# A two-layer speech encoder on eight cores: the second mixer in column halves of the array and in an order of its own, with a new start

## The chip, the cores and the metric

The kernel runs on the eight cores of one Trainium2 chip. Each core has TensorE (PE; its weight loads are shown as PEld), VectorE (DVE), ScalarE (ACT), GpSimd (POOL) and SyncE (SP), which here only issues transfers. The metric is the device time of the slowest core in microseconds (us); smaller is better.

## The reference

Two layers of a Conformer-like trunk on 512 frames of 1024 channels, with 16 learned meta tokens in front. Cut to what matters:

```python
for i in range(DEPTH):                                    # DEPTH = 2
    h_res = h_res + 0.5 * swiglu(rms_norm(h_res, ...), ffn1_w_in[i], ffn1_w_out[i])
    h = rms_norm(h_res, mix_norm[i])
    proj = h @ w_in[i]                                    # [conv a | conv b | q | k | v | gates]
    y_a = conv_module(proj[..., :2048], ...)              # a*sigmoid(b), causal depthwise conv of 31 taps,
                                                          # LayerNorm, silu, @ conv_w_out
    q, k = rms_norm(q per head), rms_norm(k per head)     # 16 query heads, 4 key heads of 64
    y_b = window_sink_attention(q, k, v, sinks[i]) @ attn_w_out[i]
    merged = sigmoid(g_A) * y_a + sigmoid(g_B) * y_b
    h_res = h_res + merged @ w_out[i]
    h_res = h_res + 0.5 * swiglu(rms_norm(h_res, ...), ffn2_w_in[i], ffn2_w_out[i])
return h_res[:, N_META:]
```

Attention is by chunks of 64 frames: a chunk sees itself, the chunk before and the meta tokens. Everything is float32, the feed-forward inner width is 2816.

## The kernel before

**Tiling.** Each core computes 64 of the 512 frames. So that no core needs another's result, it also carries what these depend on: the chunk before (a halo), the one before that, and the meta tokens, 208 token columns in all. Channels lie on the 128 partitions, tokens are the columns. What later stages don't need is dropped: the first layer works on 208 and then 144 columns, and in the second layer's mixer only the core's own 64 columns matter (94 for the convolution's inputs, which need 30 frames of history, 144 for keys and values).

**Units.** All weights are read once, as 215 units in the list `UNITS`. A full unit is 16 blocks of 128 x 128 (1 MB), an output unit of the feed-forward 11 blocks. SP issues one load per unit, in the order of the list, into a ring of 10 slots (`SLOTS`, `SLOT_OF`, `UNIT_BEFORE`); a load waits until the unit that held the slot before has been used. An eleventh and a twelfth slot (`more_wts`) come in late, in the second mixer and at its end. Every engine walks the same list of units with its own program, and they meet at semaphores: `used` (TensorE is done with a unit), `taken` (its sums have left PSUM).

**Feed-forward stages** (`in`, `out`, `last`; four of them, two a layer). In the first, third in part, and the last, weights and operands are split into a high and a low part: ACT writes `whi` (L558, `split_hi`), DVE the rest `wlo` (L1139, `split_lo`), two units ahead (`AHEAD`), and TensorE multiplies both (L883, L885; L852 in the last stage, where tokens are stationary). The others use float32 products (L845, `products`), which the hardware does in two passes: one product gives two weight loads and two matmul records.

**Mixers.** A layer's mixer has 34 units: eight `glu` (convolution inputs a and b), one `k`, four `q`, one `v`, eight `gate`, and four each of `att`, `conv` and `merge`. Their order is written out by hand in `MIXER`, the same for both layers: four `glu`, `k`, two `glu`, the `q`, `v`, two `glu`, the gates, and the rest. Work of other kinds hangs on places in this order:

- the keys' square sums after `KEY_SUMS_AFTER` (`key_stat`, `key_root`, `key_norm`), the normalised keys' halves swapped by two transfers from ACT's queue after `KEYS_AFTER` (`kswap`, L806 and L807), the queries' sums between the two halves of `v` (`query_stat`, L986), where the first `scores` also stand;
- four (first layer: nine) attention batches in a pipeline over the following units: scores, then `turn` (transposes, L1037) one unit later, `mix_values` (L1054, L1061) two units later;
- the depthwise convolution: 31 taps on eight tiles. Four tiles are scaled on ACT (L701, `scale_taps`) and added on POOL (L482), four are done on DVE (L1202, `taps`). Each unit does a number of them, `SCALED_PER_STEP` on ACT and `TAPS_PER_STEP` on DVE;
- mean and variance of the LayerNorm after `MEAN_AFTER` and `VAR_AFTER` (`stat`, L960), and then `y` (L719) for the `conv` units.

In the second mixer the operands are narrower than 128 columns. The kernel before multiplies 128 columns all the same (`wide`, and buffers filled up on POOL at L536), and takes the results that it needs.

**Start.** SP loads the parameters (312 KB), x in two halves, then the units. ACT issues five small loads, writes the operands' high parts, splits unit 0, and squares x for the norm; DVE follows. TensorE begins when unit 0 is split whole.

Of the kernel before, what the change touches and what calls it, by code (L numbers as in the profile page):

```python
# [35 lines left out]
P = 128  # L36
# [35 lines left out]
R_NORM = 0  # L72
R_CB, R_LG, R_LB = 6, 8, 10
R_GATE = 12
# [4 lines left out]
BLOCKS = 16  # L79
HALF = KF // 2  # L80
# [26 lines left out]
def list_units():  # L107
# [19 lines left out]
    for l in range(DEPTH):  # L127
        feed_forward(2 * l)
        for kind, i in MIXER:
            add(kind, l, i)  # L130
        feed_forward(2 * l + 1)
# [93 lines left out]
def build(nc, x, params, qk_gain, sinks, key_mask, token_mask, full, halves_w, out):  # L225
    ctx = ExitStack()
    with ctx:
# [24 lines left out]
        prm, qk, gkq = sb("prm", [P, KD, ROWS]), sb("qk", [P, 2 * DEPTH]), sb("gkq", [P, DEPTH])  # L252
# [54 lines left out]
        x_in, par_in, small_in, fin_out = [sem(f"x_in{h}") for h in range(2)], sem("par_in"), sem("small_in"), sem("fin_out")  # L307
        used, taken = sem("used"), sem("taken")
        hi_done, lo_done, x_hi, hh_done, hs_ready = (sem(n) for n in ("hi_done", "lo_done", "x_hi", "hh_done",
                                                                     "hs_ready"))  # L310
        u_ready, widened = sem("u_ready"), sem("widened")
# [43 lines left out]
        def wide(c):  # L355

            return c if width(c) >= P else (c[1] - P, c[1])

        def bank(u, w, tiles=2):

            n = width(operand_cols(w) if w.kind in ("in", "out") else wide(operand_cols(w)))
            return po[:, GROUP_OF[u] % BANKS, 0:tiles * n].rearrange("p (t n) -> p t n", t=tiles)

        def results(u, w, tiles=2):

            c = operand_cols(w)
            a = c[0] - wide(c)[0] if w.kind in FROM_NORM else 0
            return bank(u, w, tiles)[:, :, a:a + width(c)]
# [13 lines left out]
        def gain(n, m):  # L382
            l, which = divmod(n, 3)
            c = R_NORM + which * DEPTH + l
            return prm[:, m, c:c + 1]
# [17 lines left out]
        def attention_steps(l, kind, i):  # L403

            if (kind, i) not in MIXER:
                return None, None, None
            n = MIXER.index((kind, i)) - FIRST_SCORES
# [16 lines left out]
        def _(sp):  # L424
            sp.dma_start(prm[:, :, :], params).then_inc(par_in, 16)
            for h in range(2):
                k = slice(h * KD // 2, (h + 1) * KD // 2)
                sp.dma_start(resid[:, k, :], x[:, k, :]).then_inc(x_in[h], 16)
            for u, w in enumerate(UNITS):
                before = UNIT_BEFORE[u]  # L430
                if u in MORE_FROM:
# [16 lines left out]
        def _(pool):  # L448
# [62 lines left out]
            for u, w in enumerate(UNITS):  # L511
# [34 lines left out]
        def _(act):  # L546
            func = nc.scalar.activation

            def split_hi(u):
# [8 lines left out]
                func(whi[:, s % SPLIT_SLOTS, 0:w.blocks, :], weights(u)[:, 0:w.blocks, :], ACT.Copy).then_inc(hi_done, 1)  # L558

# [163 lines left out]
            act.dma_start(qk[:, :], qk_gain).then_inc(small_in, 16)  # L723
            act.dma_start(sink[:, :], sinks).then_inc(small_in, 16)
            act.dma_start(kmask[0:1], key_mask).then_inc(small_in, 16)
            act.dma_start(kmask[HD:HD + 1], key_mask).then_inc(small_in, 16)
            act.dma_start(tmask[:, :], token_mask).then_inc(small_in, 16)
            act.wait_ge(const_done, CONSTS)
            act.wait_ge(par_in, 16)
            for m in range(KD):  # L730
                act.wait_ge(x_in[m * 2 // KD], 16)
                operand_hi(0, m)
            split_hi(0)
            for m in range(KD):
                squares(0, m)
# [3 lines left out]
            for u, w in enumerate(UNITS):  # L739
# [55 lines left out]
                if (kind, i) == KEY_SUMS_AFTER:  # L795
# [7 lines left out]
                if (kind, i) == KEYS_AFTER:  # L803
# [9 lines left out]
                if (kind, i) == QUERY_SUMS_AFTER:  # L813
# [7 lines left out]
                if kind in TAP_STEPS:  # L821
                    scale_taps(at, inputs, SCALED_PER_STEP)
# [14 lines left out]
        def _(pe):  # L837
            mm = nc.tensor.matmul

            def products(u, dst, blocks, operand, c, begin=True, last=True, before=None):  # L840

                for n, (b, k) in enumerate(blocks):
                    if before:
                        before(k)
                    ins = mm(dst, weights(u)[:, b, :], operand[:, k, c], start=begin and n == 0,  # L845
                             stop=last and n == len(blocks) - 1, skip_group_check=True)
# [19 lines left out]
            def wide_unit(u, w):  # L866

                s, i, n, c = SPLIT_OF[u] % SPLIT_SLOTS, w.i, norm_of(w), width(STAGE_COLS[w.at])
                pe.wait_ge(lo_done, SPLIT_OF[u] + 1)
# [7 lines left out]
                for t, b, k, operand, begin, last in tiles:  # L877
                    if i == 0 and w.kind == "in":
# [189 lines left out]
            pe.wait_ge(heads_done, 4)  # L1068
            for u, w in enumerate(UNITS):
# [9 lines left out]
                c, local, operand, before = wide(operand_cols(w)), None, xg, None  # L1079
# [430 lines left out]
```

## Time and profile before

| | |
|---|---|
| median of 3 runs | 849.0 us (848.17 to 849.23) |
| the profiled execution, its own time | 848.89 us |
| its span on the slowest core (first to last instruction) | 847.3 us (all cores: 843.4 to 847.3) |
| PE busy / PEld busy | 809.2 us (95%) / 781.4 us (92%) |
| DVE / ACT / POOL busy | 509.5 / 468.1 / 232.5 us |
| granted TensorE clock, mean | 0.993 |
| read from memory | 210.92 MB, 249 GB/s over the span |

Times in the rows are microseconds from the span's start; `x16` is a number of instructions, `[3.7 <-ACT ...]` idle time of the engine before them and what ended it. A matmul's end is modelled and overlaps the next one's start, so a unit's pace is read from starts and not from one instruction's length. DMA share is the mean busy share of the core's 16 DMA engines.

### The profile page before, as it was taken

The numbers are of one execution on the slowest core, as the hardware profiler recorded it, in microseconds if no ns is written. First come the engines' busy times: TensorE is split into PE (matmuls) and PEld (weight loads), VectorE is DVE, ScalarE is ACT, GpSimd is POOL, SyncE is SP. The second block draws the span as 40 slices with busy tenths as digits, with TensorE's granted clock in tenths as the row PEclk, the third lists the DMA queues.
The fourth block names the chain that finished last, engine by engine and source line by source line (L and its number), as shares of the span: only waits on it lengthen the run. The fifth ranks groups of instructions, "written<-read, shape, count | busy, mean of one in ns | idle before, by whom it ended". The sixth has DMA issues, their size and how long they took to land.

```text
span 847.3 us, 19078 instructions; the slowest of 8 cores (843.4 to 847.3 us)
## 1 busy us (share of the span) xinstructions
PE 809.2 (95%) x6222; PEld 781.4 (92%) x6222; DVE 509.5 (60%) x981; ACT 468.1 (55%) x978; POOL 232.5 (27%) x414
## 2 busy tenths in 40 slices
PE   1999999999989999999999999999999999998997
PEld 1999999999968898999999999999999889998975
DVE  2888877633835952478871278881116354258996
ACT  4665655414777843376651276651026773259994
POOL 2311111213675630121110111110014453015760
PEclk9999999999979999999999999999999999999999
DMA  8997455965724456899656999755999768999991
GB/s 262 343 341 271 140 170 190 317 208 202 249 109 168 184 200 212 270 314 299 210 182 195 312 344 342 231 185 171 309 346 343 254 209 278 330 305 325 342 347 34
DMA packets 33465, 212.78 MB, mean 251 GB/s; under 512 B 5076, under 2 KB 5464, under 8 KB 11992
## 3 DMA queue, kind: packets, MB, share of 16 engines
q1 hardware_dynamic: 32480, 211.16, 74.4%
q8 instruction: 52, 0.85, 0.4%
q10 hardware_dynamic: 888, 0.40, 0.2%
q14 instruction: 45, 0.37, 0.1%
HBM read 210.92 MB, written 0.26 MB: 249 GB/s over the span
## 4 chain that ended last, share of the span: by engine, by line
PE 82%; ACT 8%; DVE 4%; issue 4%; DMA 1%; ACTq 0%; POOLq 0%; SPq 0%; DVEq 0%; POOL 0%
PE po L845 31%; PE po L883 13%; PE pscore L883 9%; PE po L885 6%; ACT whi L558 5%; PE ptr L883 4%; PE pscore L885 4%; PE pscore L845 4%; PE ptr L845 2%; DVE wlo L1139 2%; PE ptr L885 2%; PE po L948 2%; DMA wts<-in_full 1%; ACT tapped L701 1%; ACT ev L569 1%
## 5 line engine op out<-in xcount | busy, mean ns | idle before, releaser
L1139 DVE TENSOR_TENSOR wlo<-wts,whi 128x2048 fp32r<-128x2048 f32 (+1 forms) x111 | 243.1, 2194 | 60.9 <-ACT whi L558 60.1
L558 ACT ACTIVATE whi<-wts 128x2048 fp32r<-128x2048 f32 (+1 forms) x111 | 203.4, 1835 | 54.0 <-PE po L845 27.8
L845 PE MATMUL po<-xg,wts 128*128 128x128 f32 (+3 forms) x1280 | 163.6, 288 | 0.0
L883 PE MATMUL po<-xw,whi 128*128 128x288 f32 (+1 forms) x536 | 145.3, 353 | 19.0 <-DVE wlo L1139 18.8
L845 PEld LDWEIGHTS po<-xg,wts 128*128 128x128 f32 x1280 | 160.1, 191 | 1.5 <-issue 0.2
L885 PE MATMUL po<-xw,wlo 128*128 128x144 f32 (+1 forms) x536 | 129.3, 241 | 0.0
L482 POOL TENSOR_TENSOR cv<-cv,tapped 128x174 f32<-128x174 f32 (+1 forms) x240 | 98.5, 447 | 93.1 <-ACT tapped L701 92.7
L883 PEld LDWEIGHTS po<-xw,whi 128*128 128x128 f32 x536 | 101.9, 190 | 19.4 <-issue 19.1
L885 PEld LDWEIGHTS po<-xw,wlo 128*128 128x128 f32 x536 | 103.6, 193 | 0.0
L883 PE MATMUL pscore<-xw,whi 128*128 128x288 f32 (+1 forms) x352 | 94.3, 349 | 1.8 <-DVE wlo L1139 1.4
L507 POOL TENSOR_TENSOR hf<-sg,gu 128x208 f32<-128x208 f32 (+1 forms) x44 | 58.1, 1321 | 112.7 <-ACT sg L613 112.7
L885 PE MATMUL pscore<-xw,wlo 128*128 128x144 f32 (+1 forms) x352 | 84.1, 239 | 0.0
L701 ACT ACTIVATE tapped<-ub,prm 128x174 f32<-128x174 f32 (+1 forms) x240 | 79.5, 388 | 5.6 <-POOL cv L482 2.0
L507 POOL TENSOR_TENSOR hp<-sg,gu 128x144 f32<-128x144 f32 x44 | 28.9, 657 | 146.7 <-ACT sg L613 146.7
L883 PEld LDWEIGHTS pscore<-xw,whi 128*128 128x128 f32 x352 | 66.2, 188 | 2.4 <-issue 2.3
L885 PEld LDWEIGHTS pscore<-xw,wlo 128*128 128x128 f32 x352 | 67.3, 191 | 0.0
L1202 DVE SCALAR_TENSOR_TENSOR pstat<-ub,prm,pstat 128x174 f32<-128x174 f32 (+1 forms) x232 | 61.3, 339 | 0.9 <-DVE pstat L1202 0.5
L469 POOL TENSOR_TENSOR acc<-acc,sq 128x144 f32<-128x144 f32 (+3 forms) x48 | 31.4, 655 | 107.3 <-ACT sq L580 103.6
L852 PE MATMUL pscore<-whi,xs 128*128 128x256 f32 x176 | 44.6, 291 | 3.6 <-DVE wlo L1139 2.0
L749 ACT ACTIVATE low<-po 128x144 f32<-128x144 f32 (+1 forms) x67 | 18.1, 306 | 51.6 <-PE po L885 36.6
L883 PE MATMUL ptr<-xw,whi 128*128 128x288 f32 (+1 forms) x168 | 45.9, 349 | 0.0
L580 ACT ACTIVATE sq<-resid 128x144 f32<-128x144 f32 (+2 forms) x48 | 14.9, 318 | 50.8 <-DVE resid L1312 39.2
(204 smaller groups left out, 1385.6 us busy)
## 6 DMA issues: line engine op xcount, KB each, us to landing
wts<-in_full SPq DMA_DIRECT2D x159, 1024.0 KB, 8.6
wts<-in_halves_w SPq DMA_DIRECT2D x48, 704.0 KB, 5.0
more_wts<-in_full SPq DMA_DIRECT2D x8, 1024.0 KB, 8.6
resid<-in_x SPq DMA_DIRECT2D x2, 416.0 KB, 7.0
prm<-in_params SPq DMA_DIRECT2D x1, 312.0 KB, 3.4
out<-resid SPq DMA_DIRECT2D x4, 64.0 KB, 1.9
kswap<-kn ACTq DMA_DIRECT2D x2, 104.0 KB, 6.2
kswap<-kn ACTq DMA_DIRECT2D x2, 72.0 KB, 10.0
```

Of the source, the lines that this page charges most:

```text
L469: tt(acc[:, 0:w], first if m == 1 else acc[:, 0:w], tile, ALU.add).then_inc(acc_done, 1)
L482: tt(cv[:, j, 0:w], cv[:, j, 0:w], tapped[:, n % TAPPED, 0:w], ALU.add).then_inc(tap_added, 1)
L507: tt(dst, sg[:, n % 2, 0:w], gu[:, n % 2, 1, 0:w], ALU.mult).then_inc(h_done, 1)
L558: func(whi[:, s % SPLIT_SLOTS, 0:w.blocks, :], weights(u)[:, 0:w.blocks, :], ACT.Copy).then_inc(hi_done, 1)
L701: func(tapped[:, n % TAPPED, 0:w], src, ACT.Identity, scale=scale).then_inc(tap_scaled, 1)
L749: ins = func(low[:, t, 0:n], wide_bank(u, t)[:, n:2 * n], ACT.Copy)
L845: ins = mm(dst, weights(u)[:, b, :], operand[:, k, c], start=begin and n == 0, stop=last and n == len(blocks) - 1, skip_group_check=True)
L852: ins = mm(dst, operand[:, k, 0:P], cut(wt[:, s % SPLIT_SLOTS, :, :]), start=begin and part == 0, stop=last and part == 1, skip_group_chec ...
L883: mm(dst[:, 0:2 * c], whi[:, s, b, :], operand[:, k, 0:2 * c], start=begin, stop=False, skip_group_check=True)
L885: ins = mm(dst[:, 0:c], wlo[:, s, b, :], operand[:, k, 0:c], start=False, stop=last, skip_group_check=True)
L1139: tt(wlo[:, s, 0:n, :], weights(u)[:, 0:n, :], whi[:, s, 0:n, :].bitcast(F32), ALU.subtract)\
L1202: tap_step[j] = step(stt(partial, src, scale, partial, ALU.mult, ALU.add))
```

## The change

The second mixer gets its own order (`MIXERS`): all `glu` first, then `k`, the `q`, `v`, and the rest as before. Its `glu`, `q`, `gate`, `att`, `conv` and `merge` products take only the columns that are needed (94 or 64) and are done in column halves of the array: for each block two products with 64 stationary columns, into partitions 0 to 63 and 64 to 127 of the same PSUM bank. The widening to 128 columns and its POOL memsets go. Taps per unit depend on layer and kind. In both layers the mean's sum moves to the last gate and the variance's to the second `att`.

The start changes too: the norms' gains (24 KB) become an array of their own, loaded first; x and unit 0 are loaded in alternating pieces (`FIRST_PARTS`) and split piece by piece; the other parameters and the small loads go to SP's queue ahead of the third unit; TensorE does nine products to no use (`WARM_UPS`) once the first half of x is there.

```diff
-R_NORM = 0
-R_CB, R_LG, R_LB = 6, 8, 10
-R_GATE = 12
+NORMS = 3 * DEPTH
+R_CB, R_LG, R_LB = 0, 2, 4
+R_GATE = 6
...
+NARROW = {(kind, DEPTH - 1) for kind in ("glu", "q", "gate", "att", "conv", "merge")}
+HALVES = (slice(0, P // 2), slice(P // 2, P))
+FIRST_PARTS = [slice(0, 4), slice(4, 8), slice(8, 16)]
+WARM_UPS = 9
...
-MIXER = ([("glu", i) for i in range(4)] + [("k", 0)] + [("glu", i) for i in range(4, 6)]
-         + [("q", i) for i in range(KD // 2)] + [("v", 0)] + [("glu", i) for i in range(6, KD)]
-         + [("gate", i) for i in range(KD)] + [(kind, i) for kind in ("att", "conv", "merge") for i in range(KD // 2)])
-KEY_SUMS_AFTER, KEYS_AFTER, QUERY_SUMS_AFTER = ("glu", 4), ("glu", 5), ("v", 0)
-FIRST_SCORES = MIXER.index(QUERY_SUMS_AFTER)
-CONV_AFTER, MEAN_AFTER, VAR_AFTER = ("gate", KD - 1), ("att", 0), ("att", 2)
-TAPS_PER_STEP, SCALED_PER_STEP = 10, 8
+BEHIND = [("gate", i) for i in range(KD)] + units_of(("att", KD // 2), ("conv", KD // 2), ("merge", KD // 2))
+GLU = units_of(("glu", KD))
+MIXERS = (GLU[:4] + [("k", 0)] + GLU[4:6] + units_of(("q", KD // 2), ("v", 1)) + GLU[6:] + BEHIND,
+          GLU + units_of(("k", 1), ("q", KD // 2), ("v", 1)) + BEHIND)
+KEY_SUMS_AFTER, KEYS_AFTER = (("glu", 4), ("q", 0)), (("glu", 5), ("q", 1))
+FIRST_SCORES = [m.index(("v", 0)) for m in MIXERS]
+CONV_AFTER, MEAN_AFTER, VAR_AFTER = ("gate", KD - 1), ("gate", KD - 1), ("att", 1)
+TAPS_PER_STEP = ({"glu": 10, "k": 10, "q": 8, "v": 10, "gate": 10}, {"glu": 7, "k": 12, "q": 6, "v": 22, "gate": 9})
+SCALED_PER_STEP = ({"glu": 8, "k": 8, "q": 6, "v": 10, "gate": 7}, {"glu": 7, "k": 12, "q": 5, "v": 12, "gate": 7})
...
-        def wide(c):
-
-            return c if width(c) >= P else (c[1] - P, c[1])
...
-            sp.dma_start(prm[:, :, :], params).then_inc(par_in, 16)
-            for h in range(2):
-                k = slice(h * KD // 2, (h + 1) * KD // 2)
-                sp.dma_start(resid[:, k, :], x[:, k, :]).then_inc(x_in[h], 16)
+            sp.dma_start(norm_rows[:, :, :], norm_gains).then_inc(norms_in, 16)
+            first = full[UNITS[0].source, :, :, :]
+            for n, b in enumerate(FIRST_PARTS):
+                if n < 2:
+                    k = slice(n * KD // 2, (n + 1) * KD // 2)
+                    sp.dma_start(resid[:, k, :], x[:, k, :]).then_inc(x_in[n], 16)
+                sp.dma_start(weights(0)[:, b, :], first[:, b, :]).then_inc(first_in[n], 16)
...
+                if u == AHEAD:
+                    sp.dma_start(qk[:, :], qk_gain).then_inc(small_in, 16)
...
+                    sp.dma_start(prm[:, :, :], params).then_inc(par_in, 16)
...
-                if (kind, i) == ("glu", 0) and width(MIX_COLS[at]) < P:
-                    rest = slice(width(MIX_COLS[at]), P)
-                    for buf in (ao[:, :, rest], gates[:, 1, :, rest], y[:, :, rest]):
-                        nc.gpsimd.memset(buf, 0.0).then_inc(widened, 1)
...
+            func(tstd[:, :], ones[:, 0:2], ACT.Copy)
+            act.wait_ge(norms_in, 16)
+            for half in range(2):
+                act.wait_ge(x_in[half], 16)
+                for m in range(half * KD // 2, (half + 1) * KD // 2):
+                    operand_hi(0, m)
+                first_split_hi(half)
+            for m in range(SQ_SLOTS):
+                squares(0, m)
+            first_split_hi(2)
...
-                    ins = mm(dst, weights(u)[:, b, :], operand[:, k, c], start=begin and n == 0,
-                             stop=last and n == len(blocks) - 1, skip_group_check=True)
+                    for f in HALVES if (UNITS[u].kind, UNITS[u].at) in NARROW else (slice(0, P),):
+                        ins = mm(dst[f, :], weights(u)[:, b, f], operand[:, k, c], start=begin and n == 0,
+                                 stop=last and n == len(blocks) - 1, skip_group_check=True)
...
+                    if u == 0 and b in (0, 4):
+                        pe.wait_ge(first_lo, b // 4 + 1)
+                    if u == 0 and b == 8:
+                        pe.wait_ge(lo_done, 1)
...
+            pe.wait_ge(x_in[0], 16)
+            for _ in range(WARM_UPS):
+                mm(pstat[:, 0:P], ones[:, :], ident[:, :], start=True, stop=True)
...
-            dve.wait_ge(par_in, 16)
-            for m in range(KD):
-                dve.wait_ge(x_in[m * 2 // KD], 16)
-                x_tile(0, m)
-            for m in range(AHEAD):
+            dve.wait_ge(norms_in, 16)
+            for half in range(2):
+                dve.wait_ge(x_in[half], 16)
+                for m in range(half * KD // 2, (half + 1) * KD // 2):
+                    x_tile(0, m)
+                first_split_lo(half)
+            first_split_lo(2)
+            for m in range(1, AHEAD):
                 split_lo(m)
```

## Rows read from the trace of the kernel before

**Rows 1.** Stretches: length, PE, PEld, DVE, ACT, POOL busy; clock, DMA share, GB/s.

```profile
core 5 of [0, 1, 2, 3, 4, 5, 6, 7], span 847.3 us
600.00:668.00 68.00, 68.00 (x567) 65.61 (x566) 23.27 (x94) 28.89 (x89) 21.52 (x70) 1.00 0.98 337
668.00:717.00 49.00, 49.00 (x432) 45.43 (x431) 23.74 (x106) 29.82 (x111) 19.91 (x66) 1.00 0.70 228
717.00:829.00 112.00, 106.38 (x840) 100.71 (x840) 80.46 (x115) 83.18 (x136) 45.28 (x36) 1.00 0.97 324
```

**Rows 2.** Order of time at the start: start, length, instruction.

```profile
2.00 1.06 ACTq L725 DMA_DIRECT2D ev<-in_key_mask  x1
...
14.29 1.91 ACT L558 ACTIVATE whi<-wts 128x2048 fp32r<-128x2048 f32 x1 [2.30 <-DMA wts<-in_full]
...
18.84 0.68 PE L883 MATMUL po<-xw,whi 128*128 128x416 f32 x1 [18.84 <-DVE wlo L1139]
...
26.20 0.50 PE L883 MATMUL po<-xw,whi 128*128 128x416 f32 x1
```

**Rows 3.** First mixer: a wait (total, times, longest), order of time, a stretch.

```profile
PE pov L986 <- ACT qsq L664: 3.7, 1, 3.7
...
226.67 3.87 ACT L701 ACTIVATE tapped<-ub,prm 128x174 f32<-128x174 f32 x8
...
243.89 5.93 PE L948 MATMUL po<-wts,xg 128*80 128x256 f32 x16
...
238.20:248.50 10.30, 9.30 (x45) 7.56 (x46) 1.38 (x6) 7.33 (x16) 5.58 (x11) 0.50 0.00 0
```

**Rows 4.** First mixer's convolution outputs: waits from 325 to 330 us.

```profile
PE po L845 <- ACT y L719: 1.1, 6, 0.2
```

**Rows 5.** Second mixer, order of time: taps on POOL and DVE.

```profile
653.01 7.31 POOL L482 TENSOR_TENSOR cv<-cv,tapped 128x64 f32<-128x64 f32 x26 [4.38 <-ACT tapped L701]
...
655.58 2.04 DVE L1202 SCALAR_TENSOR_TENSOR pstat<-ub,prm,pstat 128x64 f32<-128x64 f32 x10
```

**Rows 6.** TensorE in order of time: first unit, values, start of the last feed-forward.

```profile
620.24 3.73 PE L845 MATMUL po<-xg,wts 128*128 128x128 f32 x32
...
666.31 3.68 PE L948 MATMUL po<-wts,xg 128*80 128x256 f32 x16
...
756.30 0.37 PE L852 MATMUL pscore<-whi,xs 128*128 128x256 f32 x1
```

**Rows 7.** Half-array products of the meta tokens: timeline; then by form, busy and mean ns.

```profile
307.74 0.54 PEld L1054 LDWEIGHTS pov<-ptb,v 16*64 16x64 f32 x16
...
L1054 PEld LDWEIGHTS pov<-ptb,v 16*64 16x64 f32 x16 | 0.5, 132 | 0.1
```

**Rows 8.** Second mixer's keys: order of time; the swap's median from issue to landing.

```profile
639.52 0.46 DVE L1174 TENSOR_TENSOR kraw<-po,rms 128x288 f32<-128x288 f32 x1 [3.33 <-PE po L845]
...
650.86 0.66 ACTq L806 DMA_DIRECT2D kswap<-kn  x1
...
kswap<-kn ACTq DMA_DIRECT2D x2, 72.0 KB, 10.0
```

**Rows 9.** One attention batch on DVE, in order of time.

```profile
680.33 0.46 DVE L1232 TENSOR_REDUCE smax<-pscore 128x2 f32<-128x288 f32 x1 [1.38 <-PE pscore L1016]
...
683.48 0.46 DVE L1248 TENSOR_TENSOR pw<-pw,rden 128x288 f32<-128x288 f32 x1
```

**Rows 10.** Two loads of weights: issue (first input of the second mixer; last unit), landing.

```profile
L439 SPq DMA_DIRECT2D wts<-in_full x1: 327/327/327, 596.2 to 596.2; - x1
...
DMA to landing us min/median/max: 6.9/6.9/6.9
...
L439 SPq DMA_DIRECT2D wts<-in_full x1: 328/328/328, 810.2 to 810.2; - x1
...
DMA to landing us min/median/max: 18.6/18.6/18.6
```

**Rows 11.** ACT in order of time: the last unit's split.

```profile
834.78 1.92 ACT L558 ACTIVATE whi<-wts 128x2048 fp32r<-128x2048 f32 x1 [0.26 <-PE pov L852]
```

More of the change, by code:

```diff
@@ L128, in list_units @@
         feed_forward(2 * l)
-        for kind, i in MIXER:
+        for kind, i in MIXERS[l]:
             add(kind, l, i)
@@ L307, in build @@
         x_in, par_in, small_in, fin_out = [sem(f"x_in{h}") for h in range(2)], sem("par_in"), sem("small_in"), sem("fin_out")
+        norms_in, first_hi, first_lo = sem("norms_in"), sem("first_hi"), sem("first_lo")
+        first_in = [sem(f"first_in{n}") for n in range(len(FIRST_PARTS) - 1)] + [w_in[0]]
         used, taken = sem("used"), sem("taken")
@@ L383, in gain @@
             l, which = divmod(n, 3)
-            c = R_NORM + which * DEPTH + l
-            return prm[:, m, c:c + 1]
+            c = which * DEPTH + l
+            return norm_rows[:, m, c:c + 1]
         def squares_free(name, m):
@@ L558, in split_hi, with first_split_hi @@
                 func(whi[:, s % SPLIT_SLOTS, 0:w.blocks, :], weights(u)[:, 0:w.blocks, :], ACT.Copy).then_inc(hi_done, 1)
+            def first_split_hi(part):
+                act.wait_ge(first_in[part], 16)
+                b = FIRST_PARTS[part]
+                func(whi[:, 0, b, :], weights(0)[:, b, :], ACT.Copy).then_inc(hi_done if part == 2 else first_hi, 1)
             def inner_hi(s, t):
@@ L802, in _ @@
                         squares(n, m)
-                if (kind, i) == KEYS_AFTER:
+                if kind in TAP_STEPS and (kind, i) == KEYS_AFTER[at]:
                     c = cols(KEY_COLS[at])
@@ L812, in _ @@
                     take_turned(at, turn)
[L813 removed]
+                if kind == "v":
                     query_root(at)
@@ L1078, in _ @@
                 pe.wait_ge(w_in[SLOT_OF[u]], 16 * USE_OF[u])
-                c, local, operand, before = wide(operand_cols(w)), None, xg, None
+                c, local, operand, before = operand_cols(w), None, xg, None
                 if kind in FROM_NORM:
@@ L1140, in split_lo, with first_split_lo @@
                     .then_inc(lo_done, 1)
+            def first_split_lo(part):
+                if part < 2:
+                    dve.wait_ge(first_hi, part + 1)
+                else:
+                    dve.wait_ge(hi_done, 1)
+                b = FIRST_PARTS[part]
+                tt(wlo[:, 0, b, :], weights(0)[:, b, :], whi[:, 0, b, :].bitcast(F32), ALU.subtract)\
+                    .then_inc(lo_done if part == 2 else first_lo, 1)
             def inner_lo(s, t):
@@ L1402, in _ @@
                 if kind in TAP_STEPS:
-                    taps(at, inputs, TAPS_PER_STEP // 2)
+                    taps(at, inputs, TAPS_PER_STEP[at][kind] // 2)
                 if score is not None and kind != "v":
@@ L1406, in _ @@
                 if kind in TAP_STEPS:
-                    taps(at, inputs, TAPS_PER_STEP - TAPS_PER_STEP // 2)
+                    taps(at, inputs, TAPS_PER_STEP[at][kind] - TAPS_PER_STEP[at][kind] // 2)
                 if (kind, i) == CONV_AFTER:
@@ L1454, in laid_out @@
             full.append(pair(name, l, 2 * i * P, (2 * i + 1) * P))
-    rows = [f[n] for n in ("ffn1_norm", "mix_norm", "ffn2_norm", "conv_b", "conv_ln_g", "conv_ln_b")]
+    rows = [f[n] for n in ("conv_b", "conv_ln_g", "conv_ln_b")]
     rows += [f["gate_bias"].reshape(2 * DEPTH, D), f["conv_w"].reshape(DEPTH * CONV_K, D)]
@@ L1462, in laid_out @@
     return {
+        "norm_gains": tiles(np.concatenate([f[n] for n in ("ffn1_norm", "mix_norm", "ffn2_norm")])),
         "params": tiles(np.concatenate(rows)),
```

53 lines of the change are left out of this document (25 added, 28 removed).

## The prediction, made before the changed kernel ran

> **What bounds the kernel now.** I read the stretch view first, then the order of time on each engine at the three places that the diff touches (the start, the first mixer, the second mixer), then the loads. The core of the profile has a span of 847.3 us and TensorE is never idle for long: 136.1 us of it are the second mixer, from its first matmul at 620.24 to the first of the last feed-forward at 756.30 [rows 6]. After that come 91.0 us to the end. The reader should see a second resource close behind. From 600 to 668 us the transfers fill 0.98 of their time (337 GB/s), from 717 to 829 us 0.97 (324 GB/s), and only between, from 668 to 717 us, does the share fall to 0.70 [rows 1]. There are weights to load right up to 828.8 us (the last load is asked for at 810.2 and lands 18.6 later [rows 10]); its split on ACT begins at 834.78 [rows 11]. So the last load has 6.0 us of slack, and no more. A second mixer that is faster on TensorE by itself is therefore worth at most 6 us, plus what the loads get back of the unfilled 0.30 x 49 = 14.7 us, plus some 3 us of the 0.03 in the last stretch. Everything saved before about 600 us counts in full, since loads there wait for slots that TensorE frees.
>
> **The start.** Today ACT waits for the first weight block until 14.29, TensorE begins at 18.84, and the second unit at 26.20 [rows 2]. The change puts small gains, half of x, a quarter of the block, the other half, a quarter and the rest in that order, and the big parameter array (312 KB, of which 24 stay in front) behind the second unit's weights. TensorE, ACT and DVE then work on the first unit piece by piece while it lands; what sets the pace is the second unit. Its block lands one load after the first: 14.29 + 3.1 (a load at 337 GB/s) - 0.9 (288 KB that no longer stand in front) = 16.5. ACT's split, 1.91, and the step through DVE to TensorE, 2.6 (from 14.29 + 1.91 to 18.84), give 21.0: 26.20 - 21.0 = 5.2 earlier. The small loads move from ACT's queue to SP's, with the parameters ahead of the third block; six issues of up to 1.06 us [rows 2] delay that block's issue, but its bytes stand behind two blocks anyway, and DVE needs the parameters only after the second block's split. Against it: the nine warm-up products cost nothing (TensorE waits there anyway), but TensorE works in bits with holes of some 2 us, and the clock may not stay up. I take **4.5**, between 2 (clock down through the second unit) and 7.
>
> **The first mixer.** TensorE waits 3.7 us for the query squares [rows 3]. ACT is late because each query unit has eight scaled taps ahead of the squares, 3.87 us [rows 3], about 0.47 each with POOL's pace. Six instead of eight save 0.95 a unit, over three units 2.8; DVE empties the fourth query 1.6 earlier with eight taps for ten, which is enough. The wait falls to 0.9: 2.8 saved. After that wait the granted clock was 0.50 (1.2 GHz of 2.4) for 10.3 us, and the second half of the values took 5.93 where at full clock the same 16 matmuls take 3.68 [rows 3, 6]: 2.3 more if a wait of 0.9 leaves the clock up. Mean and variance sums one or two units earlier take away the six waits for y, 1.1 us [rows 4]; the mean's adds are done on POOL before the last gate ends, so the new place adds no wait. Sum 6.2; I take **6.3** with the tiny sums at full clock, between 2 (clock still falls) and 8.
>
> **The second mixer on TensorE.** A product of 128 stationary by 128 moving columns goes as two passes: 32 records a unit, 3.73 less the last one's tail, so 0.112 us a pass or 0.87 ns a column [rows 6]. With the array in column halves the trace has one sustained case, the meta tokens' values: 16 loads of 64 columns in 0.54 us, each 132 ns long, so eight pairs step at (0.54 - 0.13)/7 = 0.059 us, both halves together [rows 7]. It has 16 rows and 32 moving columns, where the change has 128 and 64 or 94. The bound from below is 0.059 a pair for 64 columns (they stream in 0.056) and 0.082 for 94; from above it is one half after the other, 0.117 and 0.164. I take the low end: it is the same pattern of instructions. A unit of 64 columns then costs 32 x 0.059 = 1.9 us instead of 3.57, a convolution input 2.6.
>
> The Trainium skill, "TensorE: Matmul & The Clock Gate", section Part 3 (Packing small matmuls), says that a weight load overlaps with matmuls in flight only when the row groups differ, and column halves share their rows. The rows just named speak against it, since loads and matmuls of the same 16 rows step faster there than one load and one matmul together would. By that rule the sum would be that of the third rival below.
>
> **What waits there then.** I keep the clock of the trace of before, so that gains ahead of 620 are added at the end. Eight inputs and the norm's sums: 620.2 + 8 x 2.62 + 0.7 = 641.9; keys, still whole and 144 columns wide, 32 x 144 x 0.87 ns = 4.0: 645.9. Today the swap of key halves is issued 11.3 us after the keys are emptied (639.52 to 650.86) and takes 10.0 us by the median of its two transfers [rows 8], the later one more: I take 11.5. In the new order the sums come one short unit later (1.7 sooner than today's long one), but ACT has 12 taps ahead of the root instead of 8 (POOL's pace 7.31/26 = 0.28 each [rows 5]): 645.9 + 11.3 - 1.7 + 4 x 0.28 = 656.7, landed at 668. TensorE is through the four query units (1.9 each) at 653.5, finds its bank again at 656 (DVE empties the second query only behind the key norm), is through half of the values at 659.6 and stands until 668 at the first scores. **This new wait, 8 us, is the price of the order.** The second half of the values runs at the lower clock, 5.9: 674. Then the four gate units with attention: from a score's maximum at 680.33 to its weights' product at 683.94 [rows 9] are 3.6, with turn and scores on TensorE 4.9 a unit; today matmuls hide that, 1.9 does not. DVE also has its 22 taps first (10 take 2.04 [rows 5]). The fourth gate is used at 691.5 (674 and three and a half such steps), the last at 702; the mean must wait, by my estimate 5, for ACT's last taps (seven a gate at 0.28, between the attention's work) and POOL's adds; att, conv and merge, 12 x 1.9 and 2 to 3 of waits, end near 731. TensorE's own end would be 731 + 91 = 822: **25 saved.** Fewer memsets on POOL and the other tap counts cost nothing: POOL idles there.
>
> **What the loads make of it.** The first input's load is asked for at 596.2 and lands 6.9 later, 603.1 [rows 10]; 66 loads later comes the last. At 3.1 to 3.2 us each without a hole that is 603.1 + 66 x 3.15 = 811. A slot is asked for when the unit eleven before is used. The fourth gate's slot takes unit 28, which without holes would land at 691.3; it is asked for at 691.5 and lands about 6 later. That hole stays: 817. From the last split's start to the end are 847.3 - 834.78 = 12.5 [rows 11]: 829.5. That is later than 822, so the loads decide: 847.3 - 829.5 = **17.8**, between 24 (no hole; TensorE's end is just there) and 12 (a hole of 12).
>
> **Sum.** 847.3 - 4.5 - 6.3 - 17.8 = 818.7 of span. The profiled execution took 848.89, 1.6 beyond its span, and 849.0 is the median of the runs, so no correction: **820**. All best ends together: 809.9; all worst: 832.9.
>
> **Rivals.** (a) The swap lands soon enough, or other loads leave more room, and the loads never have a hole: 847.3 - 10.8 - 23.8 + 1.6 = **814**. For it: at 668 us today the loads are already full. Against: 11 slots, and gates that are paced by the softmax. (b) The clock stays down at the start and in the first mixer (2 us from each): 847.3 - 21.8 + 1.6 = **827**; twice the hole gives 826. For it: one wait of 3.7 us brought 10.3 us of half clock. (c) In a half array a load of weights does not overlap the matmuls: a pair takes 0.059 + 0.056 = 0.115, with 94 columns 0.141; 24 x 32 x 0.115 + 8 x 32 x 0.141 = 124.4 against 32 x 3.57 = 114.2, and some 3 of the swap's wait: +13, less 10.8: **851**, no change to speak of. Against it stands the step of 0.059. (d) The other side: the two halves run one after the other. 24 x 32 x 0.117 + 8 x 32 x 0.164 = 131.8, 17.6 more, with 3 of waiting 20.6, less 10.8: 857.1 + 1.6 = **859**, slower. Its place is every narrow unit; it decides from a pair of about 0.11 on (0.15 with 94 columns), where narrow units and waits together cost 10.8 more than now. For it: no full-height stationary half with 64 moving columns is in the trace.
>
> **How the numbers follow.** The forecast 0.58 (its own range 815 to 826); (a) 0.14; (b) 0.18; (c) 0.05; (d) 0.05. About 0.2% is what a measurement of this kernel can tell from no change. Forecast, (a) and (b) are faster: 0.90, and (c) as much above as below it: 0.03 same, 0.01 faster, 0.01 slower; with (d) slower 0.06. The range takes in forecast, (a) and (b) with the ends of the three terms: 810 to 832.
>
> **What would show it.** Right: the second unit's first matmul near 21; the query-square wait under 1.5 and no stretch at 0.50 in the first mixer; gate units of 1.9 on TensorE with both halves' starts together; a wait of 5 us or more at the first scores of the second mixer; loads at 0.97 or more from 700 to the last, and ACT's last splits waiting for transfers. Wrong: a pair step over 0.1; TensorE waiting in the last feed-forward for ACT and not for loads; the clock at 0.50 for long in the second mixer, where pairs at half clock would be no faster than whole arrays now.

## The result, and the profile after

The changed kernel takes **840.0 us** (median of three runs, 839.2 to 840.5) against 848.8 for the kernel before: ratio 0.9896, 95% interval 0.9876 to 0.9915. It is faster by 1.0%, where 820 (810 to 832) had been predicted: the sign was right, the size was not. In some runs some of the cores are granted a lower clock and the time is longer (859.9 us once for this kernel, and 893 to 896 us in every run of the kernel before on the chip where four of the kernels below ran first), so times are of the other runs, and rows are of cores that were not slowed so in the stretch shown, on that chip core 0.

The profiled execution took 840.51 us with a span of 838.9, 8.4 less than before. Where that comes from is read first from TensorE's order of time at the edges of the second mixer (start, length, instruction), which answers to [rows 6]:

```profile
610.82 2.81 PE L868 MATMUL po<-xg,wts 128*64 128x94 f32 x64
...
748.09 0.38 PE L875 MATMUL pscore<-whi,xs 128*128 128x256 f32 x1
```

The second mixer begins 9.4 us earlier than before and takes 137.3 us, where it took 136.1. From the last feed-forward's first product to the end are 90.8, before 91.0. So on this core, the slowest, all of the gain was made ahead of the second mixer, and the mixer that was to save 17.8 us, with 25 on TensorE alone, lost 1.2. On the other seven cores it takes 131.7 to 135.1, still far from what was to be saved.

What fills its time now is in the waits of TensorE from 610 to 750 us (total, times, longest):

```profile
PE po L868 <- issue: 21.7, 10, 3.3
PE ptr L1065 <- DVE pw L1286: 5.3, 2, 3.9
PE pscore L1040 <- DMA kswap<-kn: 3.0, 1, 3.0
```

"Issue" means that no semaphore, engine or transfer of the program held the instruction. Before there was no such wait in this stretch. The order of time shows when it comes:

```profile
614.44 3.93 PE L868 MATMUL po<-xg,wts 128*64 128x94 f32 x91
619.79 5.31 PE L868 MATMUL po<-xg,wts 128*64 128x94 f32 x126 [1.42 <-issue]
626.38 5.31 PE L868 MATMUL po<-xg,wts 128*64 128x94 f32 x126 [1.27 <-issue]
633.25 10.63 PE L868 MATMUL po<-xg,wts 128*64 128x94 f32 x201 [1.57 <-issue]
...
671.72 2.08 PE L868 MATMUL po<-xg,wts 128*64 128x64 f32 x64
...
683.35 3.68 PE L868 MATMUL po<-xg,wts 128*64 128x64 f32 x64
...
697.75 3.90 PE L868 MATMUL po<-xg,wts 128*64 128x64 f32 x128
...
725.75 5.03 PE L868 MATMUL po<-y,wts 128*64 128x64 f32 x126 [3.13 <-issue]
```

TensorE runs for 126 products, which with their weight loads are 252 records, stands for 1.0 to 3.3 us, and runs for the next 126. The page's list of queues (packets, MB, share) has the same portion: queue q8 brings instructions in packets of 0.98 MB / 60 = 16 KB. Over the whole kernel these are its lines before and after; the 8 packets more go with 2084 more records on PE and PEld, some 260 each, so it is the queue of TensorE's instructions:

```profile
q8 instruction: 52, 0.85, 0.4%
...
q8 instruction: 60, 0.98, 0.5%
```

Between 615 and 640 us q8 has this line before:

```profile
q8 instruction: 1, 0.02, 0.2%
```

and the queues are these after:

```profile
q1 hardware_dynamic: 1155, 8.41, 98.2%
q8 instruction: 4, 0.07, 1.1%
q14 instruction: 2, 0.02, 0.2%
```

The halves themselves run as fast as hoped: a unit of 64 columns takes 2.0 us (two in 3.73 from 697.75 to the next unit's 701.48, so 0.058 a pair), while instructions are there and the clock is up. After a stall it often is not (length, busy times, clock, DMA share, GB/s):

```profile
610.00:640.00 30.00, 25.74 (x545) 24.63 (x544) 11.80 (x48) 14.45 (x48) 9.20 (x32) 1.00 1.00 340
640.00:675.00 35.00, 27.93 (x402) 21.50 (x402) 16.41 (x68) 18.20 (x62) 13.62 (x47) 0.80 0.72 246
675.00:710.00 35.00, 26.18 (x550) 22.80 (x548) 18.11 (x87) 23.42 (x94) 15.64 (x54) 0.82 0.71 250
710.00:750.00 40.00, 28.38 (x744) 27.28 (x740) 12.32 (x34) 13.02 (x31) 2.99 (x10) 0.90 0.94 310
```

TensorE is busy 26 to 28 us of each 30 to 40, and in the last three stretches its granted clock falls to 0.80 to 0.90 in the mean; the gate unit at 683.35, which follows a wait of 3.9 us for the softmax, takes 3.68 instead of 2.08. Before, the clock of these stretches was 1.00 [rows 1].

The start and the first mixer, answering to [rows 2] and [rows 3]: the second unit's first product, the waits of TensorE from 180 to 350 us, and three stretches.

```profile
21.05 0.50 PE L911 MATMUL po<-xw,whi 128*128 128x416 f32 x1
```

```profile
PE pstat L988 <- POOL acc L490: 2.4, 1, 2.4
PE pov L1014 <- ACT qsq L686: 1.0, 1, 1.0
```

```profile
20.00:24.00 4.00, 3.23 (x14) 3.19 (x15) 3.94 (x10) 3.46 (x5) 0.62 (x1) 0.72 0.94 334
240.00:246.00 6.00, 6.00 (x49) 5.78 (x48) 3.18 (x9) 5.73 (x18) 3.63 (x7) 1.00 0.51 175
288.00:310.00 22.00, 19.52 (x155) 18.74 (x156) 9.53 (x33) 11.74 (x36) 13.00 (x25) 0.92 0.53 181
```

The query-square wait is 1.0 in place of 3.7, and the clock stays at 1.00 behind it; the mean's sum, now behind the last gate, waits 2.4 for POOL, and the six waits for y [rows 4] are gone.

### The profile page after: what moved, and what is told of

It reads as the page before. It is cut to its first block, busy times and chain, and to the rows that moved or that the text cites. A ratio compares the mean times of both kernels' runs of the same rounds, so it can differ in the third digit from the quotient of the medians.

```text
span 838.9 us, 21160 instructions; the slowest of 8 cores (831.4 to 838.9 us)
## 1 busy us (share of the span) xinstructions
PE 779.6 (93%) x7264; PEld 747.8 (89%) x7264; DVE 511.4 (61%) x983; ACT 464.8 (55%) x979; POOL 228.9 (27%) x411
## 4 chain that ended last, share of the span: by engine, by line
PE 70%; issue 9%; ACT 8%; DVE 7%; DMA 2%; POOL 2%; ACTq 1%; DVEq 0%; SPq 0%; POOLq 0%
PE po L868 22%; PE po L911 13%; PE pscore L911 9%; PE po L913 5%; ACT whi L575 4%; PE ptr L911 4%; PE pscore L913 4%; PE pscore L868 4%; PE ptr L868 2%; DVE pstat L1240 2%; PE ptr L913 2%; DVE wlo L1168 2%; ACT tapped L723 2%; POOL acc L490 1%; DMA kswap<-kn 1%
## 5 line engine op out<-in xcount | busy, mean ns | idle before, releaser
L868 PE MATMUL po<-xg,wts 128*64 128x64 f32 (+4 forms) x1856 | 143.4, 264 | 7.5 <-issue 7.3
L868 PEld LDWEIGHTS po<-xg,wts 128*64 128x64 f32 (+1 forms) x1856 | 138.7, 163 | 10.6 <-issue 9.0
L911 PE MATMUL po<-xw,whi 128*128 128x288 f32 (+1 forms) x536 | 146.0, 354 | 2.1 <-DVE wlo L1177 1.9
L875 PE MATMUL pscore<-wlo,xs 128*128 128x256 f32 x176 | 42.8, 281 | 0.0
```

The costliest lines, as they stand in the source:

```text
L868: ins = mm(dst[f, :], weights(u)[:, b, f], operand[:, k, c], start=begin and n == 0, stop=last and n == len(blocks) - 1, skip_group_check= ...
L875: ins = mm(dst, operand[:, k, 0:P], cut(wt[:, s % SPLIT_SLOTS, :, :]), start=begin and part == 0, stop=last and part == 1, skip_group_chec ...
L911: mm(dst[:, 0:2 * c], whi[:, s, b, :], operand[:, k, 0:2 * c], start=begin, stop=False, skip_group_check=True)
```

## The experiments

Theory: in halves a narrow unit has 128 TensorE instructions (weight loads and products) where a whole one has 64, and under full transfers of weights the next 16 KB of instructions come too late. Rivals: the new order's own waits (key swap, softmax chain) eat what the halves gain; fetching is slow whatever the transfers do; half arrays as such stall.

### The start and the first mixer alone

```diff
-NARROW = {(kind, DEPTH - 1) for kind in ("glu", "q", "gate", "att", "conv", "merge")}
+NARROW = set()                 # and wide(), the memsets, the old second order, taps and places of sums back
```

> The changed start and the changed first mixer alone; the second mixer as before (whole arrays, 128 columns, old order, old places of the sums). If the second mixer's new form gains nothing, as the used times of the changed kernel say (9.6 us ahead at its start, 7.6 to 7.9 at the end), this kernel takes 849 - 9.6 = 839 us, the same as the changed kernel within 2. If the new form did help and something else took it back later, this one is slower than the changed kernel, up to 849 - 4 = 845.

> The changed start and the changed first mixer alone, on another chip. If the second mixer's new form as a whole gained nothing: 839 us (849 less the 9.6 by which the changed kernel is ahead at the second mixer's start), within 2 of the changed kernel's 840.3. If the halves gained and the rest of the change gave it back somewhere else, over 843.

Measured: ratio 0.9908 (0.9886 to 0.9930), 841 us; the changed kernel has 0.9896. The second mixer takes 136.1 (612.07 to 748.12, core 1), as before. So the whole second mixer of the change, halves and order, is worth nothing that can be told from zero.

### The new order with whole arrays

```diff
 NARROW = set()                 # wide() and the memsets back; MIXERS, taps and sums as changed
```

> The changed kernel with its order, but whole arrays of 128 columns in the second mixer (a unit 3.6 us on TensorE, one product where the halves have two). If the order costs by itself (the first scores wait for the swap of the key halves, four gate units with attention have less work between score and turn): 3 to 8 us over the changed start and first mixer alone, so 842 to 847. If it costs only with short units, because a long unit covers each of these waits: within 2 of it.

Measured: 1.0005 (0.9992 to 1.0018), 8 us slower than the run before, at or just above the upper end of the 3 to 8 expected; the second mixer takes 144.1 (612.92 to 757.02). The order costs by itself. TensorE's waits from 610 to 760 us:

```profile
PE pscore L1050 <- DMA kswap<-kn: 2.0, 1, 2.0
PE pstat L998 <- POOL acc L496: 1.6, 1, 1.6
PE ptr L1075 <- DVE pw L1298: 0.8, 1, 0.8
```

These are 4.4 us; none of them is there with the old order. The rest is slower running behind them: the clock is 0.96 from 640 to 720 us, and the values' second half, behind the first wait, takes 5.37 where it took 3.68 [rows 6].

### Column halves in the old order

```diff
-          GLU + units_of(("k", 1), ("q", KD // 2), ("v", 1)) + BEHIND)
-KEY_SUMS_AFTER, KEYS_AFTER = (("glu", 4), ("q", 0)), (("glu", 5), ("q", 1))
+          ) * 2                # and 10 taps, 8 scaled ones in every unit of the second mixer; sums as changed
+KEY_SUMS_AFTER, KEYS_AFTER = (("glu", 4),) * 2, (("glu", 5),) * 2
```

> Column halves in the order before. Instruction-stream theory: stalls of 1.0 to 2.5 us once per 126 matmul records wherever narrow units stand, clock down after them, 837 to 845 us. Rival, the new order's waits (key swap, softmax chain) eat the gain: with the old order the halves give 820 to 828.

> Column halves in the order before, on another chip. On the first chip its cores 0 and 1 were 19 us shorter than the kernel before, and its second mixer took 121 us where the changed kernel takes 135. If that holds: 849 - 19 = 830 (826 to 833), with stalls of TensorE for instructions still there. If it came from that chip's lower clocks, which the halves feel less: 838 to 842, as the changed kernel.

Measured: 0.9786 (0.9765 to 0.9807, from two runs), 831 us; the second mixer takes 128.9 (608.87 to 737.78) on core 0. In the profiled run on the first chip it took 124.1 on core 0, not the 121 of the second expectation. TensorE's waits from 605 to 737 us:

```profile
PE po L868 <- issue: 22.9, 10, 4.0
PE ptr L1065 <- DVE pw L1286: 4.2, 4, 1.4
```

Both theories have a part. By the ratios halves give 0.9908 - 0.9786, 10 us, in the old order and 1.0005 - 0.9896, 9 us, in the new one, and the new order takes back 8 us with whole arrays and 9 with halves. The second mixers agree with that when one looks at more than one core, since with stalls they differ from core to core: 136.1 on every core (whole, old order), 142.3 to 146.0 (whole, new order), 123.4 to 128.9 on cores 0 to 3 (halves, old order) and 131.7 to 137.3 (halves, new order). The stalls for instructions are much the same in both orders, 21.1 to 24.2 us on these four cores with the old one and 16.9 to 21.9 with the new one; they are most of why halves give 10 and not some 30 (10 + 22).

### Small loads: is a fetch slow, or is it late?

```diff
+                n = 2 if w.at == DEPTH - 1 and (w.kind, w.i) in MIXERS[1] and u not in MORE_FROM else w.blocks
-                sp.dma_start(weights(u)[:, 0:w.blocks, :], src).then_inc(w_in[SLOT_OF[u]], 16)
+                sp.dma_start(weights(u)[:, 0:n, :], src[:, 0:n, :]).then_inc(w_in[SLOT_OF[u]], 16)
```

> The changed kernel, but the second mixer's units load 2 of their 16 blocks (the other blocks keep older weights), so that the transfers are nearly empty while it runs. If fetching instructions takes its time by itself, the stalls of the convolution inputs stay at 1.2 to 1.6 us and TensorE resumes 2.2 to 2.5 us after each fetch begins. If the fetches are late because full weight loads stand ahead of them, the stalls fall below 0.5 and the eight convolution inputs take 21 to 22 us instead of 26.9.

> Column halves in the old order, and the second mixer's units load 2 of their 16 blocks (the others keep older weights). If the instruction fetches are late because of the weights' transfers: stalls for instructions under 5 us instead of 23, and the second mixer 129 - 18 = 111 us or less, so that the old order with free fetches runs 6 to 10 us ahead of the new one with the same (117 us). If the fetches are slow by themselves, 125 or more.

The changed kernel with small loads (core 0), in order of time, runs seven convolution inputs, the keys and a query unit in one go, 544 products without a stall:

```profile
618.67 24.76 PE L869 MATMUL po<-xg,wts 128*64 128x94 f32 x544
```

Its queues between 615 and 640 us:

```profile
q1 hardware_dynamic: 1440, 2.23, 31.1%
q8 instruction: 5, 0.08, 1.2%
q14 instruction: 3, 0.02, 0.2%
```

The eight convolution inputs take 22.2 us (615.05 to 637.22), just above the 21 to 22 expected, where the changed kernel takes 26.9 (610.82 to 637.68). There are more instruction packets than in the changed kernel, and no stall, with 31% of the transfer time taken in place of 98%. The beginnings of the packets of q8 (us, from the transfers in the two traces) show the rest; each packet is under way for 0.9 to 1.4 us in both kernels:

```
changed kernel: 617.37  623.97  630.70  637.65     TensorE goes on at 619.79  626.38  633.25
small loads:    620.25  624.24  627.59  633.13  637.61     no stall
```

Under full transfers a packet begins every 6.6 to 7.0 us and TensorE goes on 2.4 to 2.6 us after each beginning; with small loads they begin as close as 3.35 us. So a fetch is not slow, it is late beside the weights; how it comes to its turn among them, no row shows. 252 records in 6.8 us are 37 a us, so by this estimate a unit of 128 takes some 3.45 us, whatever the array could do. The seven convolution inputs behind the norm's sums come near it (614.44 to 637.68 us, 3.32 each; with small loads 2.65), against 3.57 as whole arrays, which use only 18 a us. In the conv and merge units, where 126 products need less time (two units of 64 columns in 3.73 us), the packets still begin 7.2 to 7.5 us apart (716.12, 723.51, 730.74, 738.21) and the stalls are longer: the pace is that of the fetches and not of the work.

Stalls are left over the whole second mixer, in the new order (core 0) and in the old (core 6):

```profile
PE po L869 <- issue: 5.8, 4, 3.4
...
PE po L869 <- issue: 7.8, 5, 3.1
```

The mixer takes 120.2 (615.05 to 735.25), 17 less than with full loads, and 116.2 (611.27 to 727.45). The old order's 111 was not reached: beside the stalls 3.4 of waits for the softmax and 2.5 for the query squares are left. The order's advantage shrinks to 4 us on these two cores.

### Whole arrays with the narrow columns

```diff
-NARROW = {(kind, DEPTH - 1) for kind in ("glu", "q", "gate", "att", "conv", "merge")}
+NARROW = set()
```

> The changed kernel with whole-array products of 94 and 64 moving columns in place of the column halves: half as many TensorE instructions a unit. Theory of the instruction stream (TensorE stands after every 252 instructions or so until the next 16 KB of them have come): its stalls vanish if a pass takes about 0.11 us whatever its columns, as the head sums with two columns suggest (0.13 a pass); units then take 3.5 to 3.7 us as before and the whole takes 838 to 844. If a pass of 64 columns takes 0.06, a unit takes 1.9 with half the instructions and the whole falls to 825 or less. Rival, the order's waits eat the gain: then the waits at the first scores and in the gates stay and the time goes up by the missing gain of the halves, to 855 or more.

A unit with 64 moving columns takes no less than one with 128, and half-way through the gates, behind a wait of 2.7 us for the softmax, the clock falls and stays down (order of time, and one stretch, core 0):

```profile
672.55 3.68 PE L868 MATMUL po<-xg,wts 128*128 128x64 f32 x32
...
685.66 7.09 PE L868 MATMUL po<-xg,wts 128*128 128x64 f32 x32
```

```profile
720.00:760.00 40.00, 40.00 (x189) 40.00 (x189) 4.62 (x23) 11.67 (x37) 6.89 (x23) 0.50 0.51 184
```

There are no stalls for instructions, as the theory has it, but the span of core 0 is 907 us, far beyond the 838 to 844 that I had given: the half clock (1.2 GHz) over the rest of the mixer, 0.50 from 685 to 821 us, was in neither theory. This kernel ran on that one chip alone, where its second mixer takes 200 to 202 us on every core. With 128 moving columns, in the same order on another chip, the clock was at 0.50 from 669 to 672 us, behind a wait of 2.0 us, and at 1.00 again from 673; the column halves with small loads, on the same chip and core, had it back at 1.00 some 6 us after a wait of 5.2 us. Why it stayed down here, no run shows.

### Fewer instructions: halves and whole arrays mixed, in the old order

By blocks, by output tile, and by unit; the wide layout is kept where a whole array writes.

```diff
+                    narrow = (UNITS[u].kind, UNITS[u].at) in NARROW and n % 2            # by blocks
+                    narrow = (UNITS[u].kind, UNITS[u].at) in NARROW and blocks[0][0]     # by output tile
...
-NARROW = {(kind, DEPTH - 1) for kind in ("glu", "q", "gate", "att", "conv", "merge")}
+NARROW = {(kind, DEPTH - 1, i) for kind in (...) for i in range(1, KD, 2)}                # by unit
```

> Old order, and in each narrow unit of the second mixer every second block as a whole array of 128 columns, the others in halves: 96 instructions a unit in place of 128. Instruction-stream theory: under full transfers 256 instructions come every 6.6 to 7 us, so 128 of them can't go faster than 3.4 us a unit, but 96 can go in 2.6; TensorE needs (3.57 + 1.9)/2 = 2.73 a unit (3.1 for convolution inputs). Stalls for instructions fall from 23 us to under 8, the second mixer from 127 to 129 us to 115 to 120, and the time to 820 to 826, where the loads decide. Rival, the stalls belong to the half arrays themselves (their loads of weights, not their number of instructions): then the stalls halve at most with the halved number of half-array blocks, whole blocks cost what they cost, and the time is between that of the halves and that of whole arrays, 831 to 840.

By blocks it is much slower: 1.0602 (1.0577 to 1.0628), 900 us, and both theories had expected a gain or little change. Two att units took 10.96 us with the clock at 1.00 and no wait before them:

```profile
745.32 10.96 PE L887 MATMUL po<-ao,wts 128*128 128x128 f32 x96
```

In the trace one whole block and one in halves step at 0.683 us (16 such pairs in these 10.96), twice the 0.224 + 0.118 of their own: 0.17 us for each of two changes of the array's shape, if both cost the same. The Trainium skill, "TensorEngine Tiling (Array Packing)", section Key Properties, says that changing the tiling mode drains TensorE; the trace agrees in that time is lost with each pair of changes, 0.34 us. That price was tested by changing the shape once or twice a unit.

> Old order; each narrow unit does its first output tile with whole arrays and its second in halves: two changes of shape a unit. If a change of shape costs 0.17 us each, as the run with alternating blocks says (16 a unit: 2.73 + 16 x 0.17 = 5.45, measured 5.45), a unit takes 2.73 + 0.34 = 3.1 and the second mixer some 125 us, the time 826 to 832. If what costs is the half block itself behind a whole one, not the change, a unit stays above 4 and the time above 860.

> Old order; in the second mixer every second narrow unit is done in halves, the others as whole arrays of 128 columns, so that the array changes its shape once a unit. The run before showed 0.683 us for one whole block and one block in halves, where 0.224 and 0.118 were their own prices: 0.17 for each change of shape. A pair of units then takes 3.57 + 1.9 + 0.34 = 5.8 us with 192 instructions, 33 a us, below the 37 a us that come under full transfers (256 in 6.9 us): no more than 5 us of stalls for instructions. Second mixer 136 - (12 x 1.67 + 4 x 0.95) + 32 x 0.17 = 118, against 127 to 129 with halves everywhere; the time 820 to 827, where the loads decide. If the stalls stay at 10 us or more because the fetches come in bursts, 829 to 834, no better than halves everywhere.

By output tile: 0.9735 (0.9717 to 0.9752), 826 us, second mixer 122.8 (614.20 to 737.02); two att units in its order of time:

```profile
700.08 6.15 PE L887 MATMUL po<-ao,wts 128*128 128x128 f32 x96
```

3.07 a unit, as 2.73 + 2 x 0.17 says. By unit: 0.9751 (0.9734 to 0.9769), 828 us, second mixer 120.3 (613.11 to 733.39), 118 expected; two merge units take 5.78 (721.83 to 727.61), 5.8 expected. All waits of TensorE from 605 to 733 us, and a stretch:

```profile
PE ptr L1076 <- DVE pw L1299: 2.0, 2, 1.4
PE pov L1025 <- ACT qsq L697: 0.7, 1, 0.7
PE pscore L1051 <- DMA kswap<-kn: 0.2, 1, 0.2
```

```profile
680.00:720.00 40.00, 40.00 (x630) 38.58 (x632) 17.83 (x88) 20.55 (x71) 13.74 (x47) 1.00 0.89 294
```

No stall for instructions is left, and the clock of this stretch is at 1.00. It is not that the loads are smaller: from 615 to 640 us they fill as much as in the changed kernel, with 3 packets of instructions instead of 4.

```profile
q1 hardware_dynamic: 1138, 8.28, 98.1%
q8 instruction: 3, 0.05, 0.7%
```

With a quarter fewer instructions a unit than halves everywhere, and more work for the array, both are faster than halves everywhere. They are the best versions found, 12 to 14 us below the changed kernel, and by unit the loads begin to bind. ACT's waits there in the last feed-forward, from 733 to 826 us:

```profile
ACT ev L602 <- PE pov L886: 4.9, 1, 4.9
ACT whi L586 <- DMA wts<-in_full: 3.2, 3, 1.9
```

### The sums' places

```diff
-CONV_AFTER, MEAN_AFTER, VAR_AFTER = ("gate", KD - 1), ("gate", KD - 1), ("att", 1)
+CONV_AFTER = ("gate", KD - 1)                                                    # on halves in the old order
+MEAN_AFTER, VAR_AFTER = (("att", 0), ("att", 0)), (("att", 2), ("att", 2))
```

> As the run before, and the mean's and variance's sums in both layers back behind the first and third att. In the first mixer the changed kernel waits some 3.6 us for the mean before its first att unit, and got 1.1 of waits for y in return: 2.5 us less there if the sums go back. In the second mixer the loads decide by then, so that little is left of it at the end: 827 to 830, 0 to 3 below the run before. If the wait before the first att has another cause, it stays and the two are equal within 1.

Measured: 0.9793 (0.9778 to 0.9809), not to be told from 0.9786 without it. In the first mixer, from the last gate's first product to the norm's sums behind the last merge unit, the trace has 60.4 us with the sums back (294.99 to 355.38) and 61.3 in the changed kernel (293.16 to 354.43): 0.9 of the expected 2.5.

## Why the prediction was wrong, and where it was right

**The start**, 4.5 expected, 3.6 measured (second unit used at 27.7 instead of 31.3). Its first product came at 21.05, forecast 21.0. The doubt about the clock was the right one: 0.72 from 20 to 24 us, so that the second unit takes 6.6 us and not 5.1.

**The first mixer**, 6.3 expected, 6.0 measured, a near hit by luck, out of two parts that were each off. The query squares gave 7.0 instead of 5.1 (the wait is 1.0, forecast 0.9, and the clock stays up): the sum took back the half clock for the second half of the values alone, and what stands ahead of them ran at it too [rows 3]. But "the new place adds no wait" was wrong for the mean: POOL's adds are not done, TensorE waits 2.4 and runs at 0.92 around it, so that the sums cost 0.9 where 1.1 was to be gained.

**The second mixer on TensorE** is where it failed, at the step "A unit of 64 columns then costs 32 x 0.059 = 1.9 us instead of 3.57, a convolution input 2.6". The pair step is right, 0.058, with 128 rows too (0.081 with 94 columns, forecast 0.082), and so the rivals (c) and (d), which start from a step of 0.115 to 0.117, are excluded as mechanisms. But a step that 16 loads of the meta tokens keep for 0.54 us was taken for the pace of a stage. Nothing in the sum asked how fast TensorE's instructions come; in the second mixer of the kernel before they need one packet in some 14 us, and no wait of it shows this. At 128 instructions a unit under full transfers the pace is some 3.45 us. The mixer was to take 111 us (620.2 to 731) and took 137.3; 21.7 of it are these stalls, and more went into the lower clock behind them. With small loads it takes 120.2, so 17 of the missing 26 us are shown to hang on the transfers; of the other 9, stalls that are left in that run make 5.8. This cause was among none of the rivals. The 0.87 ns a column, read from whole arrays, is not the price of a moving column there, since 64 of them took as long as 128 (0.115 us a pass); for the halves the figures that it gave came out.

**The new wait at the first scores**, 8 us expected, 3.0 measured, because stalls had made the units ahead of it late by then. The forecast of 668 is by the clock of the trace before; with the 9.4 us gained ahead it means 658.6 here, and the scores ran at 665.24, 6.6 late. The values' second half took 5.75 at the lower clock, forecast 5.9. The step that the order costs something was right; with whole arrays it costs 8 us in all. As the sum had a price of this size in it, the order is not part of what the sum missed; but the old order, 8 to 9 us faster with the same halves, was not weighed against it.

**The loads decide**: not in this kernel. The last unit lands at 821.5 and is used at 833.5, and ACT's last splits wait for TensorE. ACT's waits from 750 us to the end:

```profile
ACT ev L591 <- PE pov L875: 4.9, 1, 4.9
ACT whi L575 <- PE pov L875: 1.6, 4, 0.5
```

So the term of 17.8 measured -1.0 on the slowest core: -1.2 in the mixer, 0.2 behind it. The sum's rule that the later of TensorE and the loads decides was not put to the test here, as TensorE came last by far. Of the three signs named for a wrong forecast, two came: the last feed-forward waits for no load, and the clock is down for long in the second mixer; the third, a pair step over 0.1, did not.

The rule of the Trainium skill that was weighed there ("TensorE: Matmul & The Clock Gate", Part 3, Packing small matmuls: a weight load overlaps with matmuls in flight only when the row groups differ) would have given 851. Pairs with the same rows at 0.058 us speak against it for a run of halves. Whether the 0.17 us at a change of shape have to do with it, no run shows.

## What to carry to other kernels

Count instructions as well as columns: a form that does the same work with more, shorter TensorE instructions needs its instruction packets more often, and when the transfers are full the packets come late; look at the instruction queue's packets and at waits for "issue" beside a busy DMA. Here a mixture of forms with fewer instructions and some wasted columns beat the leaner form, as long as the array's shape changes once or twice a unit and not at each block. Test an order and a form of work apart: here the form was worth 9 to 10 us and the order cost 8 to 9.

## What the runs showed of the hardware

- Instructions of TensorE come in packets of 16 KB, some 252 records each. Beside full weight loads a packet began every 6.6 to 7.0 us (37 records a us); beside small loads packets began as close as 3.35 us.
- A change between whole-array and half-array products cost 0.17 us, taken as half of what a pair of changes costs (0.683 us for a pair of blocks instead of 0.342).
- Whole-array products with 64 moving columns took as long as with 128 (3.68 us for 32 passes), and on the one chip where they ran the granted clock fell to 0.50 behind a wait of 2.7 us for the softmax and stayed there from 685 to 821 us; with 128 columns, on another chip, it was at 0.50 from 669 to 672 us, behind a wait of 2.0 us, and then at 1.00.
